# Attention values in column tiles of 64, and the sums of probabilities by a matmul with ones in column tiles of 32

**Profile.** How to read it: one execution, slowest core, us unless ns; L and a number is a source line. 1 busy time by engine, 2 the same in 40 slices (tenths; PEclk the granted TensorE clock), 3 DMA queues, 4 the chain that set the end, 5 groups by cost and what they waited for, 6 DMA issues and landing times. The chain is left out here.

```text
span 3528.4 us, 48977 instructions; the slowest of 8 cores (3498.2 to 3528.4 us)
## 1 busy us (share of the span) xinstructions
PE 2725.1 (77%) x14932; PEld 1204.1 (34%) x14932; DVE 1319.1 (37%) x2783; ACT 1866.2 (53%) x2607; POOL 186.8 (5%) x197
## 2 busy tenths in 40 slices
PE   5687777776656561788989889988888873899999
PEld 1344444442222230333333333333333321333333
DVE  1455555553212112302123123223234452666655
ACT  0566666662112110698978878978788752311111
POOL 0000000000000001000000000000000001121210
PEclk8789889988777765899999999999999986999999
DMA  5644444443121216101010011011101115222212
GB/s 162 155 116 107 111 108 116 110 116 91 66 81 46 81 44 140 42 1 35 1 35 20 15 33 26 6 31 29 29 28 28 35 37 164 63 60 48 54 19 96
DMA packets 149888, 228.21 MB, mean 65 GB/s; under 512 B 71332, under 2 KB 96676, under 8 KB 149318
## 3 DMA queue, kind: packets, MB, share of 16 engines
q1 hardware_dynamic: 136168, 202.70, 20.5%
q0 software_dynamic: 13472, 22.38, 3.2%
HBM read 202.80 MB, written 34.89 MB: 67 GB/s over the span
## 5 line engine op out<-in xcount | busy, mean ns | idle before, releaser
L1460 ACT ACTIVATE PT<-bk 128x1024 bf16<-128x1024 f32 x1168 | 1135.2, 1023 | 257.5 <-PE bk L1336 215.7
L1336 PE MATMUL bk<-MQ,KT 128*128 128x512 bf16 x2176 | 654.2, 381 | 104.7 <-ACT PT L1460 97.5
L1355 PE MATMUL bk<-PT,Vsel 128*128 128x512 bf16 x2176 | 652.6, 382 | 21.3 <-DVE osb L1486 21.3
L1336 PEld LDWEIGHTS bk<-MQ,KT 128*128 128x128 bf16 x2176 | 164.5, 97 | 438.5 <-issue 377.2
L1502 DVE TENSOR_SCALAR rsc<-bk 128x1 f32<-128x1 f32 x128 | 20.0, 156 | 783.7 <-PE bk L1385 783.3
L1355 PEld LDWEIGHTS bk<-PT,Vsel 128*128 128x128 bf16 x2176 | 211.1, 97 | 287.8 <-issue 37.9
L1734 ACT ACTIVATE rst<-bk 128x512 f32<-128x512 f32 x128 | 76.2, 597 | 381.7 <-PE bk L1687 348.2
L1700 PE MATMUL bk<-W2b,hid 128*128 128x512 bf16 x1024 | 241.8, 378 | 21.5 <-DVE x L1788 18.9
L1687 PE MATMUL bk<-hT,W1b 128*128 128x512 bf16 x1024 | 228.2, 382 | 15.0 <-ACT rst L1734 7.5
L477 PE MATMUL bk<-Wkv,xT 128*128 128x512 bf16 (+1 forms) x1024 | 223.5, 367 | 0.0
L1788 DVE TENSOR_TENSOR x<-bk,x 128x512 f32<-128x512 f32 x256 | 176.1, 691 | 81.2 <-PE bk L1700 63.5
(11 more groups left out here) (198 smaller groups left out, 3105.0 us busy)
## 6 DMA issues: line engine op xcount, KB each, us to landing
xs<-xr SPq DMA_DIRECT2D x128, 512.0 KB, 4.8
wst_a<-w_ada SPq DMA_DIRECT2D x8, 2048.0 KB, 8.9
w2st<-w_ff SPq DMA_DIRECT2D x32, 512.0 KB, 4.7
wst<-w_ada SPq DMA_DIRECT2D x4, 2048.0 KB, 17.0
xt_scr<-xT SPq DMA_DIRECT2D x32, 256.0 KB, 5.8
fxT<-xt_scr SPq DMA_DIRECT2D x16, 512.0 KB, 10.1
xo<-xr SPq DMA_DIRECT2D x16, 512.0 KB, 3.4
out<-xo SPq DMA_DIRECT2D x16, 512.0 KB, 2.7
```

The lines of the kernel that those rows point to most:

```text
L1336: mm = e.matmul(o, lhsT=lk, rhs=MQ[p][g][:, s_ // 16, :], start=True, stop=(mk is None))
L1355: mm = e.matmul(OB[g], lhsT=lv, rhs=PT[n % 3][:, g * 512:(g + 1) * 512], start=(idx == 0), stop=(idx == nb - 1))
L1460: e.activation(out=PT[n % 3][:], in_=SC[n % 2][:], func=AF.Exp).then_inc(a_e, 1)
```

**Timings so far.**

| what | value |
|---|---|
| time, median of 3 runs (range) | 3528.08 us (3526.11 to 3532.51) |
| the profiled execution: its time, its span | 3529.52 us, 3528.4 us |
| spans of the 8 cores | 3498.2 to 3528.4 us |
| first to last exponential of a block (L1460) | 1414.8 to 2931.8 us |
| PE busy, share of the span | 2725.1 us, 77% |
| ACT busy, share of the span | 1866.2 us, 53% |
| DVE busy, share of the span | 1319.1 us, 37% |

**Computes.**

```python
s_s = einsum('btgrd,bgtnld->bgrtnl', q, k_g) * scale - slopes * d_s     # selected blocks
p_s = softmax(where(ok_s, s_s, -1e30))
o_s = einsum('bgrtnl,bgtnld->btgrd', p_s, v_g)
s_w = einsum('btgrd,bkgd->bgrtk', q, k_w) * scale - slopes * d_w        # sliding window of 512
p_w = softmax(where(ok_w, s_w, -1e30))
o_w = einsum('bgrtk,bkgd->btgrd', p_w, v_w)
out = gate0 * o_c + gate1 * o_s + gate2 * o_w
```

**Change tried.** The values of the two groups go into two column tiles of 64, rows 0 to 63 and 64 to 127 of one bank. The sums of the probabilities are no longer a 65th column: after every second block (and the last of a branch) matmuls with 32 columns of ones as weights put the sums of two blocks and two groups into the four column tiles of 32 of a second bank. There are four buffers `PT` instead of three. The copy to SBUF takes 128 partitions instead of 65. `outT` has four transposes of 128 x 128 instead of eight of 65 x 128, and four matmuls with two columns `sel` that add up the two partial sums of each group; VectorE then handles both groups in one operation each.

```diff
-    PT = [sb("PT%d" % j, [128, 1024], BF16, st) for j in range(3)]
+    PT = [sb("PT%d" % j, [128, 1024], BF16, st) for j in range(4)]
...
-    osb = [sb("osb%d" % g, [65, 512], F32, st) for g in range(2)]
-    otmp = sb("otmp", [128, 4, 64], F32, st)
+    osb = [sb("osb%d" % j, [128, 512], F32, st) for j in range(2)]
+    otmp = sb("otmp", [128, 8, 64], F32, st)
+    sel = sb("sel", [128, 2], F32, st)
...
         for g in range(2):
             if w == 0:
-                o = (s_ * 2 + g) * 66
-                lv = Vflat[:, o:o + 128]
+                lv = m.Vsel[:, s_, g, 0:64]
             else:
-                o = idx * 132 + g * 66
-                lv = vwb[p][:].rearrange("p a d -> p (a d)")[:, o:o + 128]
-            mm = e.matmul(OB[g], lhsT=lv, rhs=PT[n % 3][:, g * 512:(g + 1) * 512], start=(idx == 0), stop=(idx == nb - 1))
+                lv = vwb[p][:, idx, g * 66:g * 66 + 64]
+            mm = e.matmul(OB[0][64 * g:64 * g + 64, :], lhsT=lv, rhs=PT[n % 4][:, g * 512:(g + 1) * 512], start=(idx == 0), stop=(idx == nb - 1))
+        if idx % 2 or idx == nb - 1:
+            for t in range(idx - idx % 2, idx + 1):
+                for g in range(2):
+                    r = 64 * (t % 2) + 32 * g
+                    mm = e.matmul(OB[1][r:r + 32, :], lhsT=m.onesb[:, 0:32], rhs=PT[(n - idx + t) % 4][:, g * 512:(g + 1) * 512],
+                                  start=(t < 2), stop=(t + 2 >= nb))
         mm.then_inc(p_o, 1)
...
         if what == "outT":
             e.wait_ge(v_osb, 2 * (2 * k + n + 1))
-            for g in range(2):
-                for r in range(4):
-                    mm = e.transpose(out=bank(g)[:, r * 65:(r + 1) * 65], in_=osb[g][0:65, r * 128:(r + 1) * 128], identity=ident[0:65, 0:65])
+            if k == 0:
+                e.wait_ge(v_sel, 2)
+            for r in range(4):
+                e.transpose(out=bank(0)[:, r * 128:(r + 1) * 128], in_=osb[0][:, r * 128:(r + 1) * 128], identity=ident[:])
+            for r in range(4):
+                mm = e.matmul(bank(1)[:, 2 * r:2 * r + 2], lhsT=osb[1][:, r * 128:(r + 1) * 128], rhs=sel[:], start=True, stop=True)
...
-                if n >= 3:
+                if n >= 4:
+
                     e.wait_ge(p_o, n - 2)
-                e.activation(out=PT[n % 3][:], in_=SC[n % 2][:], func=AF.Exp).then_inc(a_e, 1)
+                e.activation(out=PT[n % 4][:], in_=SC[n % 2][:], func=AF.Exp).then_inc(a_e, 1)
...
             for g in range(2):
-                e.tensor_copy(out=osb[g][0:65, :], in_=OB[g][0:65, :]).then_inc(v_osb, 1)
+                e.tensor_copy(out=osb[g][:], in_=OB[g]).then_inc(v_osb, 1)
```

More of the change, by code:

```diff
@@ L1186, in stage_attn @@
     rsc = sb("rsc", [128, 16], F32, st)
-    rsb = sb("rsb", [128, 16], F32, st)
-    osb = [sb("osb%d" % g, [65, 512], F32, st) for g in range(2)]
-    otmp = sb("otmp", [128, 4, 64], F32, st)
+    rsb = sb("rsb", [128, 24], F32, st)
+    osb = [sb("osb%d" % j, [128, 512], F32, st) for j in range(2)]
+    otmp = sb("otmp", [128, 8, 64], F32, st)
+    sel = sb("sel", [128, 2], F32, st)
     xo = sb("xo", [128, D], F32, st)
-    Vflat = m.Vsel[:].rearrange("p a g d -> p (a g d)")
     d_la, d_lb = [sem("at_d_la0"), sem("at_d_la1")], [sem("at_d_lb0"), sem("at_d_lb1")]
@@ L1197, in stage_attn @@
     p_s, a_e, p_o, v_osb = sem("at_p_s"), sem("at_a_e"), sem("at_p_o"), sem("at_v_osb")
+    v_sel = sem("at_v_sel")
     p_f, f_rel, v_topk, v_at, v_c = sem("at_p_f"), sem("at_f_rel"), sem("at_v_topk"), sem("at_v_at"), sem("at_v_c")
@@ L1391, in pe_step @@
             e.wait_ge(v_osb, 2 * (2 * k + n + 1))
-            for g in range(2):
-                for r in range(4):
-                    mm = e.transpose(out=bank(g)[:, r * 65:(r + 1) * 65], in_=osb[g][0:65, r * 128:(r + 1) * 128], identity=ident[0:65, 0:65])
+            if k == 0:
[4 more added lines that the diff above has]
+                mm = e.matmul(bank(1)[:, 2 * r:2 * r + 2], lhsT=osb[1][:, r * 128:(r + 1) * 128], rhs=sel[:], start=True, stop=True)
         if what == "mixT":
             e.wait_ge(f_rel, FI["outT", k, 1] + 1)
-            e.wait_ge(v_at, 4 * (k + 1))
+            e.wait_ge(v_at, 2 * (k + 1))
             for j in range(4):
@@ L1466, in dve @@
     def dve(e):
+        for g in range(2):
+            e.tensor_tensor(out=sel[:, g:g + 1], in0=ident[:, 32 * g:32 * g + 1], in1=ident[:, 64 + 32 * g:65 + 32 * g], op=ALU.add).then_inc(v_sel, 1)
         done = [0]
@@ L1547, in step @@
                 e.wait_ge(p_f, f + 1)
[L1548 to L1569, removed]
@@ new lines, in step @@
+                gv = gates[p][:].rearrange("p (g r b) -> p g r b", g=2, b=3)[:, :, :, 1 + n]
+                after_own()
+                own(e.tensor_scalar(out=rsb[:, 0:8], in0=bank(1)[:, 0:8].rearrange("p (r g) -> p g r", g=2), scalar1=1e-30, scalar2=None, op0=ALU.max))
+                after_own()
+                own(e.reciprocal(out=rsb[:, 8:16], in_=rsb[:, 0:8]))
+                after_own()
+                own(e.tensor_tensor(out=rsb[:, 16:24].rearrange("p (g r) -> p g r", g=2), in0=rsb[:, 8:16].rearrange("p (g r) -> p g r", g=2),
+                                    in1=gv, op=ALU.mult))
@@ new lines, in step @@
+                after_own()
+                if 2 * k + n > 0:
+                    e.wait_ge(v_at, 2 * k + n)
+                e.tensor_tensor(out=otmp[:].rearrange("p (g r) d -> p g r d", g=2), in0=bank(0).rearrange("p (r g d) -> p g r d", g=2, d=64),
+                                in1=rsb[:, 16:24].rearrange("p (g r) -> p g r", g=2).unsqueeze(3).broadcast_to([128, 2, 4, 64]),
+                                op=ALU.mult).then_inc(f_rel, 1)
+                e.wait_ge(f_rel, f + 1)
+                e.tensor_tensor(out=attn[p][:], in0=attn[p][:], in1=otmp[:], op=ALU.add).then_inc(v_at, 1)
```

**Outcome.** Slower: a run takes 3.1% more time than it did.

The kernel after takes 3638.22 us (median of 4 runs): 1.0306 times the time before, 95% interval 1.0282 to 1.0329, by that ratio about 108 us slower. The profiled execution has a span of 3633.0 us. In some executions the cores of one die are slowed by a few per cent; intervals and the experiments' times leave these out, and for one experiment, the sums in column tiles of 64, only one execution is left (in the others the slowest core of the die that was not slowed took 3592 to 3603 us).

What follows compares the result with a forecast made beforehand. ScalarE was taken as the limit where only blocks run, TensorE where fillers are slipped in. Losses of 55 us with fillers and 23 elsewhere, less some 15, made about +62 us: 3590 us, likeliest range 3465 to 3720.

Steps and rivals of the forecast that it cites:

- The step on side-by-side tiles: Value matmuls and sums of ones: side-by-side column tiles take one matmul's length, 0.75 us of streams per block instead of 0.86.
- The step on the price of a change: TensorE in the attention blocks: five tile-shape changes per two blocks at 0.10 us each, giving 1.00 us per block.
- The stretch where 32-column matmuls followed full ones: Nearest profile row: eight 32-column matmuls start before the full ones' records end, about 0.217 us apart, suggesting under 0.165.
- The mis-sized term: Attention blocks without fillers: TensorE's 1.00 us per block is 0.03 above ScalarE's 0.97, costing 23 us.
- A term that did not show clearly: Output transposes and VectorE steps: fewer of them save some 15 us.
- The strongest case for the other side: Attention stage: nearly free shape changes double TensorE's slack to 0.22 us, some 70 us of waits vanish; faster given 0.29.

**Why the prediction was right in direction and range, and too small in size.**

**The cause.** The change made the kernel 108 us slower because TensorE pays about 0.115 us each time the column width of its weights changes (128, 64, 32), and the new order does that five times in two blocks. That is 0.29 us per block, against 0.11 us saved by running matmuls side by side. A block on TensorE went from 0.86 to 1.04 us, past the 0.955 us per block at which exponentials followed each other before, so TensorE became the limit where it had not been: if that held in each of the 1168 blocks, it would make 1168 x (1.04 - 0.955) = 99 us, an estimate, of the 108.

**What shows it.** Loading the values 64 columns wide in the kernel before, with nothing else of the change but the shape (and the sums left out), raised a block from 0.86 to 1.09 us and the time to 3684.57 us, worse than the full change. Giving scores, values, sums and the fillers spread over the blocks the one width of 64, while still making all the sums by matmuls, took the time from 3638.22 to 3557.86 us: 80 of the 108 us came back, and the gaps between the steps were gone. Leaving out the matmuls with ones and keeping the rest of the change took 3520.05 us, no different from before, so the new output transposes, VectorE's steps and the fourth buffer are not the cost. Narrow weights themselves are not the cost: behind weights of the same width they are loaded 0.21 us ahead, and the next matmul starts 0.215 us after the last.

**The step on side-by-side tiles held.** The prediction took two column tiles of 64, or four of 32, for the time of one matmul. They took 0.41 and 0.40 us from first start to last end; one takes 0.38, two in a row 0.59. In the kernel with everything in 64 columns the next matmul starts 0.22 us after a pair, against 0.43 after two in a row. The Trainium skill's page "TensorEngine Tiling (Array Packing)", section Theoretical Speedup, gives up to 2x for a dimension of at most 64. The trace agrees: 0.22 us against 0.43.

**The step on the price of a change was nearly right.** It was put at 0.10 us per change, between nothing and the 0.165 by which a matmul's record outlasts the next start; it measured 0.115. The stretch where 32-column matmuls followed full ones was named for it, but no working led from there to 0.10, so the closeness is partly luck. The stretch did hold a price: the last full-width matmul there starts at 884.23 us and the first narrow one at 884.33, 0.10 us apart, where the short full-width ones before it were 0.025 apart. In the kernel after the weights behind a change are loaded no earlier than their own matmul; how much of the 0.115 us is the array emptying and how much this load that can't run ahead was not separated. The Trainium skill's page "TensorEngine Tiling (Array Packing)", section Key Properties, says that a change of tiling mode, not of the tile alone, drains TensorE. The trace agrees in where the gaps stand: 0.11 to 0.13 us at each change of width, none between matmuls of one width.

**The mis-sized term was the share of the loss in blocks without filler work.** The prediction put TensorE at 1.00 us there and ScalarE at 0.97, so 0.03 us lost per block in two thirds of them, 23 us, and 0.14 in the third that has fillers, 55 us; with 15 us taken off, about 62 us in all. Measured were 58 us in the blocks without other work and 50 in those with it (75 and 33 where only matmuls count as other work, not the exponentials of the fillers). Without fillers the exponentials followed each other every 0.955 us before and every 1.04 after, so 0.085 us is lost there instead of 0.03. The 0.97 came from dividing ScalarE's busy time by the count, which holds blocks where it had to wait and its operations no longer overlapped. The 0.955 is not ScalarE's own pace either: it follows itself after 0.92 us, and half of the blocks wait for the loop through the two banks of scores, 1.91 us for two blocks. With fillers the loss was a little less than expected: the period of a head with its six blocks went from 6.15 to 6.78 us, 0.105 per block, not 0.14. A small difference of two rates that are close to each other goes far wrong when either is off by 0.04.

**A term that did not show clearly.** Some 15 us were taken off for fewer output transposes and VectorE steps. With the matmuls with ones left out and the rest of the change kept, the kernel took 3520.05 us, 0.9983 times the time before, with an interval that holds 1. In the one profiled execution its first to last exponential take 1507.8 us against 1517.0, so some 9 us of the term may have come; whether they did, and from which step, the runs don't separate.

**The strongest case for the other side**, 3458 us, asked for changes that cost almost nothing; they cost 0.115 us each. Without the matmuls with ones the pair of values saved one stream per block and paid two changes, which came out even at 0.86 us. What tipped it was the sums: half a stream and half a change more per block, 0.165 us by these prices, 0.18 by the blocks of the two kernels.

**Open.** With all in 64 columns 28 us of the loss remain; in the profiled execution the stage is 19.5 us longer than before (1536.5 against 1517.0). The loop through the two banks of scores explains a part: scores in halves take 0.62 us from first start to last end instead of 0.59, and two exponentials without fillers take 1.94 us instead of 1.91, an estimated 17 us over 1168 blocks if all ran at that pace. That was read from the trace and not tested, and the rest was not traced.

**What to carry to other kernels.**

Count the changes of column width on TensorE, not only the streams saved: here a change cost 0.115 us, over half of a stream of 512 columns, so a pair of tiles between full-width neighbours only breaks even. If column tiles are used, give all the work that alternates the same width, the filler work too. Where two engines are within a tenth of each other, take the pace of the limiting one from a long run of its operations, not from its busy time over their count, and look whether that pace is its own or that of a loop through both engines and their buffers.

**What the runs showed of the hardware that was not expected.**

Column tiles of one width cost full-size matmuls nothing in their rate: scores of 128 columns split into two tiles of 64, with twice the instructions, still take 0.43 us for two streams, though the last of them ends 0.03 us later (0.62 us from first start to last end, against 0.59). And the price of a change does not depend on its direction or kind: 128 to 64, 64 to 128, 64 to 32 and 32 to 128 show 0.54, 0.34, 0.34 and 0.33 us where 0.43, 0.215, 0.215 and 0.215 are the streams alone, 0.11 to 0.13 us each. The weights behind such a change are loaded no earlier than their own matmul starts (2006.74 us for both), while behind weights of the same width they are loaded 0.21 us ahead.
